# A decoder block's first tile: input weights loaded without waiting for the convolution's taps, and taps copied inside SBUF

## The chip, the cores and the metric

One Trainium2 chip, eight cores. Each core runs the same program on one of eight batch entries and nothing is shared between the cores. The time is device microseconds of the slowest core.

## What is computed

A decoder block with two sub-layers. Only the first one, the token mixer, is touched by the change. For one batch entry (`x` is 4096 tokens by 1024 channels):

```python
mod = silu(c) @ w_ada + b_ada
sh1, sc1, g1, sh2, sc2, g2 = split(mod, 6)
h = layer_norm(x) * (1 + sc1) + sh1
a_val, a_gate, u_pool, gate_a, gate_b = split(h @ w_in)       # 512, 512, 512, 1024, 1024 columns
ya = causal_dwconv(a_val * sigmoid(a_gate), w_dw_a, b_dw_a)   # 31 taps, depthwise
ya = silu(layer_norm(ya, ln_a_g, ln_a_b)) @ w_pw_a
yb = (grouped product of causal means of 2, 4, 8, 16 tokens of u_pool) * pool_scale
mix = (sigmoid(gate_a) * ya + sigmoid(gate_b) * yb) @ w_out
x = layer_norm(ALPHA * x + g1 * mix, ln1_g, ln1_b)
# second sub-layer: gated MLP with a 3-tap causal convolution, then a layer norm
```

## The kernel before

The 4096 tokens are cut into eight tiles of 512. Eight passes of the mixer come first, then eight of the MLP. TensorE's program is one list in a fixed order, and so is each other engine's, so an instruction that waits holds up all behind it on its engine.

**TensorE in one mixer tile.** Eight projections (`proj`, L579, eight matmuls each) give the values and gates of the GLU in four chunks; four more give the pool input; `gate(it, j)` (L629) makes two projections for merge gate j, eight gates in all; `conv` (L590) makes the 31-tap convolution for chunk c out of a tile `taps`; `stats` (L603) sums for the layer norm over channels; `unmix_phases` (L615) restores the order of tokens; `branches(it, j)` (L637) makes four matmuls of `w_pw_a` and one of `w_pool`; `transposes(it + 1)` turns the next tile's normalised rows. In tile 0 the order is: 12 projections, `idle_products(16)` (matmuls with no use, L556), conv 0 to 3, gates 0 and 1, stats, gate 2, `idle_products(12)`, unmix, branches 0 and 1, gate 3, branch 2, gate 4, branch 3, gate 5, branch 4, gate 6, branch 5, gate 7, transposes of tile 1, branches 6 and 7. From tile 1 on, gates 0 and 1 stand ahead of the convolution, and the output product `mix_out` of the tile before (L656) stands around stats.

**The taps.** VectorE's `gate_glu` (L1099) writes a GLU chunk into `glu` in SBUF. `store_glu` (L872) issues its copy to the DRAM tensor `glu_d` on ScalarE's DMA queue. SyncE's `load_taps` (L318) waits for that store and issues four loads for each chunk, each into 32 partitions of `taps` with its own shift of the token axis: 256 runs of 536 bytes for each load. `conv` waits for the four loads of its chunk.

**The weights.** GpSimd issues the loads that also cast from float32 to bfloat16: `w_ada` in parts, then fourteen loads of `w_in` (`load_in(m)`, L1367; two projections each, so gate j needs load 6 + j). Loads 0 to 7 are issued at once. In the pool loop of tile 0 GpSimd then waits for all taps of tile 0, and issues load 8, `wpw`, `wpool`, loads 9 to 13 and 2048 KB of `w_ada` for `g1`. `mod_rows` (L537) multiplies by that last one in tile 1, after GLU chunk 1; VectorE adds the bias and folds `g1` into `w_out` (`fold`, L1116) as rows of `w_out` arrive.

**ScalarE and the rest.** `gates` (L884) takes the sigmoid of each gate into one of three slots of `sc`; `gate_products` (L1105, VectorE) multiplies the two branches in place, and GpSimd adds them into `mg`. The rows of tile 1 are loaded by SyncE's `load_front(1, s)` (L279) once gate 1 of tile 0 is done; VectorE's `front_stats` (L1039), ScalarE's `rstd0` and `normalise` (L799, L817) and, after the transposes, `modulate` (L843) make tile 1's input between the branches of tile 0. In every tile, GpSimd's pool sums (L1408) begin from ScalarE's `pool_in` (L878), then come GpSimd's squares of the convolution's output (L1371), VectorE's `presum` (L1125), and `stats`.

Of the kernel before, what the change touches and what calls it, by code (L numbers as in the profile page):

```python
# [61 lines left out]
def build_nc(nt=NT):  # L62
# [24 lines left out]
    glu_d = dmid("glu", [8 * P, PAD + S // 2], BF16)  # L87
# [57 lines left out]
    o_gs, o_r, o_y = take(4096), take(17280), take(8192)  # L145
    glu = at("glu", o_gs, [P, 4, 2, HB], BF16)
# [16 lines left out]

    nrm = (sc[:, 4, :], sc[:, 5, :], at("sq0", o_gs, [P, T])[:, :], at("sq1", o_gs + 2048, [P, T])[:, :])
# [15 lines left out]
    zeros = at("zeros", o_w, [P, 8, PAD], BF16)  # L180
# [21 lines left out]
    q_zero = sig("q_zero", 16)  # L202
    q_glu = [sig("q_glu%d" % c, 16) for c in range(4)]
    q_tap = [sig("q_tap%d" % c, 64) for c in range(4)]
# [25 lines left out]
    v_sum = sig("v_sum", 8)  # L230
# [41 lines left out]
    bank_mod = C[0]  # L272

# [4 lines left out]
    def sync_program(e):  # L278
# [72 lines left out]
        e.wait_ge(*p_set.at(0, 1))  # L351
        e.dma_start(out=glu_d[:, 0:PAD].rearrange("(c p) t -> p c t", p=P), in_=zeros[:, :, :]).then_inc(q_zero.sem, 16)

        for it in range(nt):
# [3 lines left out]
            for c in range(4):  # L358
                load_taps(it, c)
                if it == 1 and c > 0:  # L360
                    load_out_weight(3 + c)
            if it == 0:
                e.wait_ge(*t_g.at(0, 3))
# [11 lines left out]
            if it > 0:  # L375
                for s in range(NSUB):
                    if s == 0:
                        e.wait_ge(q_tap[3].sem, 64 * (it + 1))
                    load_res(it - 1, s)
# [134 lines left out]
    def tensor_program(e):  # L514
# [114 lines left out]
        def gate(it, j):  # L629
            pair = gate_pair[j]  # L630
# [6 lines left out]
        def branches(it, j):  # L637
            bc, bd = branch_pair[j]
# [43 lines left out]
        for it in range(nt):  # L682
            for c in range(4):
# [7 lines left out]
                if it == 1 and c == 1:  # L691
                    mod_rows(2, ada_a, C)
# [25 lines left out]
            gate(it, 2)  # L718
            if it == 0:
                idle_products(12, E[0])  # L720
# [68 lines left out]
    def scalar_program(e):  # L789
# [63 lines left out]
        def conv_out(it, c):  # L853
# [18 lines left out]
        def store_glu(it, c):  # L872
            e.wait_ge(*v_glu.at(it, c))
            e.dma_start(out=glu_d[2 * c * P:(2 * c + 2) * P, PAD + it * HB:PAD + (it + 1) * HB].rearrange(
                "(p w) t -> p w t", w=2), in_=glu[:, c, :, :]).then_inc(
                q_glu[c].sem, 16)
# [30 lines left out]
        for it in range(nt):  # L907
            for c in range(4):
                if it > 0 and c in (0, 2):
                    e.wait_ge(*p_merge.at(it - 1, 5 if c == 0 else 6))  # L910
                e.activation(out=sc[:, sig_slot[c], :], in_=ps[:, glu_pair[c][1], :], func=AF.Sigmoid)._wait_ge(
                    *t_a1.at(it, 2 * c + 1)).then_inc(a_sig.sem, 1)
                if c > 0:
                    store_glu(it, c - 1)
# [5 lines left out]
            store_glu(it, 3)  # L920
# [8 lines left out]
            for h in range(2):  # L929
# [5 lines left out]
                if it > 0:  # L935
                    gates(it, h)
            for c in range(4):
                conv_out(it, c)
            if it == 0:
                gates(it, 0)  # L940
                gates(it, 1)
# [15 lines left out]
            gates(it, 2)  # L957
            if it > 0:
                rstd(a_ln1, it - 1, 0, lnt[:, 1, :], mv1[:, :, 1], rs1[:, :], v_ln1.at(it - 1, 11))
            for j in range(3, KC):  # L960
                gates(it, j)
                if it == 0 and j in (4, 5):
                    for s in (2 * j - 8, 2 * j - 7):
                        normalise(1, s)
                if it == 0 and j in (3, 4):
                    rstd0(1, j - 3)
# [56 lines left out]
    def vector_program(e):  # L1023
# [583 lines left out]
```

## Time and profile before

| | before |
|---|---|
| three runs | 1639.52, 1655.05, 1669.6 us (median 1655.05) |
| profiled execution | 1643.45 us |
| its span, slowest core (core 2) | 1641.9 us |
| TensorE busy | 1569.2 us, 96% |
| VectorE, ScalarE, GpSimd busy | 1235.8, 864.2, 573.5 us |
| SyncE's DMA queue | 107152 packets, 151.71 MB |
| GpSimd's DMA queue | 12832 packets, 38.54 MB |
| ScalarE's DMA queue | 8704 packets, 4.20 MB |

Times in the rows are microseconds from the span's start on core 2. In a timeline row come start, duration, engine, line, operation, output and inputs, and in brackets how long the engine sat idle before it and what ended that. PE is TensorE, DVE VectorE, ACT ScalarE, POOL GpSimd, SP SyncE; ACTq is ScalarE's sequencer issuing a DMA. In the view of DMA queues q0 is GpSimd's queue, q1 SyncE's and q10 ScalarE's; the columns are packets, megabytes, and the time their packets took as a share of all 16 DMA engines over the window.

### The profile page before, as it was taken

To read this page: it belongs to the slowest core of one execution; us is meant where nothing else is said; L and a number is where in the kernel's file an instruction comes from. 1 tells how busy PE (TensorE), PEld (TensorE's weight loads), DVE (VectorE), ACT (ScalarE), POOL (GpSimd) and SP (SyncE) were. 2 spreads that over 40 slices of the span, in tenths; PEclk is the share of its full clock that TensorE was granted. 3 is DMA by queue.
4 is the path that set the end of the run, shared out by engine and by line. 5 is a ranking of instruction groups with operands and counts; after the bars stand their busy time and mean duration, and the time that the engine had idled before them with its cause. 6 is when DMAs were issued, how large, how long until landed. Compare 5 with 4: busy or idle time off the path is not lost.

```text
span 1641.9 us, 24843 instructions; the slowest of 8 cores (1632.4 to 1641.9 us)
## 1 busy us (share of the span) xinstructions
PE 1569.2 (96%) x8554; PEld 740.3 (45%) x8698; DVE 1235.8 (75%) x1775; ACT 864.2 (53%) x1655; POOL 573.5 (35%) x772
## 2 busy tenths in 40 slices
PE   2888899999999999999999999999999999999997
PEld 1434445454545444444444444444444444444443
DVE  2154787878778785898699698697796886985986
ACT  2365628282737364637637357275375374473650
POOL 1141444434343434427215234044053152241340
PEclk9999999999999999999999999999999999999999
DMA  9997656767675756998622212222112221122101
GB/s 177 160 188 191 166 155 131 181 129 179 132 178 126 178 128 157 220 193 204 193 90 91 64 60 83 77 77 71 72 70 71 90 90 52 64 90 65 65 1 64
DMA packets 128812, 196.04 MB, mean 119 GB/s; under 512 B 40112, under 2 KB 81328, under 8 KB 127152
## 3 DMA queue, kind: packets, MB, share of 16 engines
q1 hardware_dynamic: 107152, 151.71, 31.6%
q0 software_dynamic: 12832, 38.54, 15.2%
q10 hardware_dynamic: 8704, 4.20, 0.9%
q8 instruction: 71, 1.16, 0.3%
q14 instruction: 53, 0.43, 0.1%
HBM read 180.47 MB, written 56.14 MB: 144 GB/s over the span
## 4 chain that ended last, share of the span: by engine, by line
PE 76%; DMA 9%; DVE 6%; ACT 3%; issue 2%; SPq 2%; POOL 1%; DVEq 0%; ACTq 0%; POOLq 0%
PE ps L757 32%; PE ps L771 18%; PE ps L584 16%; PE ps L665 5%; PE ps L642 3%; DMA sb_xs<-x 2%; DMA glu<-sb_glu 2%; DMA sb_ada_b<-wada 2%; SPq L327 1%; DMA sb_win<-win 1%; DMA sb_taps<-glu 1%; ACT sb_xb L821 1%; DVE sb_xr L1060 1%; DVE sb_st L1035 1%; PE ps L651 1%
## 5 line engine op out<-in xcount | busy, mean ns | idle before, releaser
L757 PE MATMUL ps<-sb_hT,sb_wup 128*128 128x512 bf16 x2760 | 609.0, 380 | 3.0
L757 PEld LDWEIGHTS ps<-sb_hT,sb_wup 128*128 128x128 bf16 x2816 | 276.0, 98 | 334.5 <-issue 8.8
L584 PE MATMUL ps<-sb_hT,sb_win 128*128 128x512 bf16 x1752 | 396.1, 381 | 8.6 <-DMA sb_win<-win 2.5
L771 PE MATMUL ps<-sb_wdn,sb_gT 128*128 128x512 bf16 x1379 | 303.8, 379 | 2.1 <-POOL sb_gT L1474 0.6
L584 PEld LDWEIGHTS ps<-sb_hT,sb_win 128*128 128x128 bf16 x1792 | 174.3, 98 | 219.0 <-issue 10.4
L1474 POOL TENSOR_TENSOR sb_gT<-sb_yg,sb_sc 128x512 bf16<-128x512 f32 x176 | 224.1, 1275 | 46.5 <-ACT sb_yg L985 46.5
L771 PEld LDWEIGHTS ps<-sb_wdn,sb_gT 128*128 128x128 bf16 x1408 | 137.8, 98 | 166.8 <-issue 1.0
L1463 POOL TENSOR_TENSOR sb_mg<-sb_sc 128x512 bf16<-128x512 f32 x64 | 104.7, 1637 | 260.2 <-DVE sb_sc L1112 260.1
L999 ACT ACTIVATE sb_yg<-ps,sb_cols 128x512 f32<-128x512 f32 x176 | 137.7, 782 | 65.1 <-PE ps L757 64.8
L999 ACT ACTIVATE sb_sc<-ps,sb_cols 128x512 f32<-128x512 f32 x176 | 136.0, 773 | 42.0 <-PE ps L757 30.4
L1279 DVE SCALAR_TENSOR_TENSOR sb_sc<-ps,sb_cols,sb_sc 128x511 f32<-128x511 f32 x176 | 130.9, 744 | 27.4 <-ACT sb_stash L1002 26.4
L1483 POOL TENSOR_TENSOR sb_sc<-sb_sc,sb_carry 128x2 f32<-128x2 f32 x154 | 30.0, 195 | 330.5 <-DVE sb_sc L1282 328.6
L985 ACT ACTIVATE sb_yg<-sb_yg 128x512 f32<-128x512 f32 x176 | 111.1, 631 | 55.7 <-POOL sb_yg L1483 41.4
L1279 DVE SCALAR_TENSOR_TENSOR sb_yg<-ps,sb_cols,sb_yg 128x511 f32<-128x511 f32 x176 | 131.0, 744 | 9.5 <-ACT sb_stash L1002 7.6
L1282 DVE SCALAR_TENSOR_TENSOR sb_sc<-ps,sb_cols,sb_sc 128x510 f32<-128x510 f32 x176 | 131.8, 749 | 6.2
L1282 DVE SCALAR_TENSOR_TENSOR sb_yg<-ps,sb_cols,sb_yg 128x510 f32<-128x510 f32 x176 | 131.8, 749 | 6.2
L1035 DVE BATCH_NORM_STATS2 sb_st<-sb_xr 128x6 f32<-128x512 f32 x184 | 116.5, 675 | 0.5
L665 PE MATMUL ps<-sb_wout,sb_mg 128*128 128x512 bf16 x497 | 111.5, 379 | 2.8 <-DVE sb_wout L1119 1.4
L893 ACT ACTIVATE sb_sc<-ps 128x512 f32<-128x512 f32 x128 | 68.9, 597 | 77.4 <-POOL sb_mg L1463 66.8
L793 ACT ACTIVATE sb_lnt<-sb_mv,sb_eps_t 128x1 f32<-128x1 f32 (+1 forms) x40 | 11.8, 295 | 179.0 <-DVE sb_mv L1319 178.8
L1483 POOL TENSOR_TENSOR sb_yg<-sb_yg,sb_carry 128x2 f32<-128x2 f32 x154 | 30.0, 195 | 206.8 <-DVE sb_yg L1282 206.8
L1058 DVE SCALAR_TENSOR_TENSOR sb_xs<-sb_xs,sb_mv,sb_ln2g 128x1024 f32<-128x1024 f32 x31 | 39.8, 1285 | 68.4 <-ACT sb_rs L794 68.4
(123 smaller groups left out, 1614.7 us busy)
## 6 DMA issues: line engine op xcount, KB each, us to landing
sb_xr<-x SPq DMA_DIRECT2D x64, 512.0 KB, 5.8
sb_xs<-x SPq DMA_DIRECT2D x60, 512.0 KB, 4.0
sb_taps<-glu SPq DMA_DIRECT2D x128, 134.0 KB, 5.6
x<-sb_xr SPq DMA_DIRECT2D x32, 512.0 KB, 3.4
out<-sb_xs SPq DMA_DIRECT2D x31, 512.0 KB, 2.6
wsc<-wff POOLq DMA_DIRECT2D x21, 512.0 KB, 6.7
sb_win<-win POOLq DMA_DIRECT2D x14, 512.0 KB, 34.3
sb_wup<-wsc SPq DMA_DIRECT2D x14, 512.0 KB, 12.8
```

The costliest lines, as they stand in the source:

```text
L584: mm = e.matmul(ps[:, b, :], lhsT=win[:, k, kc, :], rhs=hT[it % 2][:, kc, :], start=(kc == 0), stop=(kc == KC - 1))
L665: mm = e.matmul(ps[:, b, :], lhsT=mg[:, kc, s * P:(s + 1) * P], rhs=wout[:, kc, h * 512:(h + 1) * 512], start=(kc == 0), stop=(kc == KC - 1))
L757: mm = e.matmul(ps[:, b, :], lhsT=wup[n][:, w, kc, :], rhs=hT[0][:, kc, :], start=(kc == 0), stop=(kc == KC - 1))
L771: mm = e.matmul(ps[:, b, :], lhsT=gT[:, n, s * P:(s + 1) * P], rhs=wdn[:, n, h * 512:(h + 1) * 512], start=(n == 0), stop=(n == NFF - 1))
L893: e.activation(out=sc[:, 2 * (j % 3) + w, :], in_=ps[:, pair[w], :], func=AF.Sigmoid)._wait_ge(*t_g.at(it, 2 * j + w)).then_inc(a_gate.sem, 1)
L985: e.activation(out=yg[n % NY], in_=yg[n % NY], func=AF.Gelu_apprx_tanh).then_inc(a_gelu.sem, 1)
L999: e.activation(out=(yv, yg)[w][n % NY], in_=ps[:, b, :], func=AF.Identity, scale=u_col(C_WDWF, 2, ch), bias=cols[:, C_BDWF + ch:C_BDWF + c ...
L1035: e.bn_stats(out=st[:, s, a, :], in_=rows[:, a * 512:(a + 1) * 512]).then_inc(sg.sem, 1)
L1279: e.scalar_tensor_tensor(out=y[:, 1:T], in0=ps[:, b, 0:T - 1], scalar=u_col(C_WDWF, 1, ch), in1=y[:, 1:T], op0=ALU.mult, op1=ALU.add)._wai ...
L1282: e.scalar_tensor_tensor(out=y[:, 2:T], in0=ps[:, b, 0:T - 2], scalar=u_col(C_WDWF, 0, ch), in1=y[:, 2:T], op0=ALU.mult, op1=ALU.add)._wai ...
L1463: e.tensor_tensor(out=mg[:, j, :], in0=sc[:, q, :], in1=sc[:, q + 1, :], op=ALU.add)._wait_ge(*v_gate.at(it, 2 * j + 1)).then_inc(p_merge. ...
L1474: e.tensor_tensor(out=gT[:, n, :], in0=yg[n % NY], in1=yv[n % NY], op=ALU.mult)._wait_ge(*a_gelu.at(it, n)).then_inc(p_g.sem, 1)
```

## The change

- **Weights.** GpSimd issues `load_in` 0 to 10 at once. The wait for the taps of tile 0 is gone: at its old place in the pool loop follow `wpw`, `wpool`, loads 11 to 13 and the part of `w_ada`.
- **Taps.** `glu_d` is gone. `glu` has 16 columns of history ahead of each chunk, filled by a copy on VectorE from `hist`, which a second copy refills after chunk 3. Each chunk's taps are eight copies inside SBUF, each of 128 runs of 536 bytes: four are issued by SyncE (even partitions) and four by ScalarE (odd partitions, `odd_taps`, at the places of `store_glu`). The columns of `w_in` are put in another order on the host to fit.
- **Gates of tile 0.** Gates 0 and 1 stand ahead of the convolution, where the 16 idle products were, gates 2 and 3 after it, gate 4 after stats, followed by 8 idle products; gates 5, 6 and 7 among the branches. Two more slots for them lie in the buffer that tile 1's input uses later (`early`).
- **Tile 1's rows** are loaded once gate 3 is done; `front_stats` of tile 1 comes one gate later in VectorE's list.
- **`mod_rows`** in tile 1 comes after GLU chunk 3, and the folds after it.

```diff
 def load_taps(it, c):
     if it == 0 and c == 0:
-        e.wait_ge(q_zero.sem, 16)
         e.wait_ge(*t_mod.at(3, 0))
     if it > 0:
         e.wait_ge(*t_conv.at(it - 1, c))
-    e.wait_ge(q_glu[c].sem, 16 * (it + 1))
+    if c == 0:
+        e.wait_ge(*v_hist.at(it, 0))
+    e.wait_ge(*v_glu.at(it, c))
     for j in range(4):
-        x0 = it * HB + PAD - 12 - j
-        e.dma_start(out=taps[32 * j:32 * j + 32, 8 * c:8 * c + 8, :],
-                    in_=glu_d[2 * c * P:(2 * c + 2) * P, x0:x0 + 268].rearrange("(g p) t -> p g t", g=8)).then_inc(
-            q_tap[c].sem, 16)
+        e.dma_start(out=taps[32 * j:32 * j + 32:2, 8 * c:8 * c + 8, :],
+                    in_=glu[:, c, 0, 4 - j:272 - j]).then_inc(q_tap[c].sem, 16)
...
-def store_glu(it, c):
+def odd_taps(it, c):
...
     e.wait_ge(*v_glu.at(it, c))
-    e.dma_start(out=glu_d[...], in_=glu[:, c, :, :]).then_inc(q_glu[c].sem, 16)
+    for j in range(4):
+        e.dma_start(out=taps[32 * j + 1:32 * j + 32:2, 8 * c:8 * c + 8, :],
+                    in_=glu[:, c, 1, 4 - j:272 - j]).then_inc(q_tap[c].sem, 16)
...
 # GpSimd
-for m in range(8):
+for m in range(11):
     load_in(m)
...
 if it == 0 and g == 1:
-    for c in range(4):
-        e.wait_ge(q_tap[c].sem, 64)
-    load_in(8)
     e.dma_start(out=wpw[:, :, :].rearrange("p c d -> p (c d)"), in_=wpw_d).then_inc(q_wpw.sem, 16)
     e.dma_start(out=wpool[:, :], in_=wpool_d).then_inc(q_wpool.sem, 16)
-    for m in range(9, 14):
+    for m in range(11, 14):
         load_in(m)
...
 # TensorE
-    if it == 1 and c == 1:
+    if it == 1 and c == 3:
         mod_rows(2, ada_a, C)
...
-if it > 0:
-    gate(it, 0)
-    gate(it, 1)
-else:
-    idle_products(16, E[0])
+gate(it, 0)
+gate(it, 1)
 for c in range(4):
     conv(it, c, conv_bank[c])
 if it == 0:
-    gate(it, 0)
-    gate(it, 1)
+    gate(it, 2)
+    gate(it, 3)
...
-gate(it, 2)
+gate(it, 2 if it > 0 else 4)
 if it == 0:
-    idle_products(12, E[0])
+    idle_products(8, E[0])
...
 # VectorE, ahead of GLU chunk 0 and after GLU chunk 3
+e.tensor_copy(out=glu[:, :, :, 0:PAD], in_=hist[:, :, :, :])._wait_ge(*t_a1.at(it, 0)).then_inc(v_hist.sem, 1)
...
+    e.tensor_copy(out=hist[:, :, :, :], in_=glu[:, :, :, HB:HB + PAD])._wait_ge(*v_glu.at(it, 3)).then_inc(v_hist.sem, 1)
```

## Rows read from the trace of the kernel before

**Rows 1.** PE timeline, from conv 3 of tile 0 to the start of tile 1.

```profile
78.52 1.51 PE L597 MATMUL ps<-sb_taps,sb_wt 128*32 128x256 bf16 x32 [0.72 <-DMA sb_taps<-glu]
...
97.89 1.02 PE L642 MATMUL ps<-sb_zT,sb_wpw 128*128 128x512 bf16 x4 [0.90 <-DMA sb_wpool<-wpool]
...
102.67 3.75 PE L584 MATMUL ps<-sb_hT,sb_win 128*128 128x512 bf16 x10 [2.46 <-DMA sb_win<-win]
...
112.33 1.03 PE L642 MATMUL ps<-sb_zT,sb_wpw 128*128 128x512 bf16 x4
...
113.41 3.62 PE L584 MATMUL ps<-sb_hT,sb_win 128*128 128x512 bf16 x16
...
127.70 1.99 PE L572 MATMUL ps<-sb_identb,sb_xb 128*128 128x128 bf16 x32 [0.66 <-ACT sb_sc L893]
...
134.40 8.62 PE L584 MATMUL ps<-sb_hT,sb_win 128*128 128x512 bf16 x32
```

**Rows 2.** DMA queues from 38 to 129 us (columns as told above).

```profile
q0 software_dynamic: 2424, 10.65, 73.3%
q1 hardware_dynamic: 4991, 4.55, 22.2%
```

**Rows 3.** DMA queues from 55 to 62 us.

```profile
q0 software_dynamic: 302, 1.11, 93.5%
q10 hardware_dynamic: 297, 0.14, 10.1%
```

**Rows 4.** DMA queues from 96 to 108 us.

```profile
q0 software_dynamic: 362, 1.32, 66.9%
q1 hardware_dynamic: 361, 1.34, 36.0%
```

**Rows 5.** DMA queues from 67 to 77 us.

```profile
q1 hardware_dynamic: 3609, 1.82, 102.7%
```

**Rows 6.** DVE timeline, GLU chunk 0 of tile 0.

```profile
47.49 0.69 DVE L1102 TENSOR_TENSOR sb_glu<-ps,sb_sc 128x512 bf16<-128x512 f32 x1 [6.58 <-ACT sb_sc L911]
```

**Rows 7.** DMA queues from 38 to 53 us.

```profile
q0 software_dynamic: 686, 2.51, 103.4%
```

**Rows 8.** DMA queues from 85 to 91 us.

```profile
q0 software_dynamic: 105, 0.82, 98.8%
```

**Rows 9.** DMA queues from 116 to 123 us.

```profile
q0 software_dynamic: 75, 1.11, 94.7%
```

**Rows 10.** Windows: busy time by engine, then granted clock, DMA share, GB/s.

```profile
103.40:106.80 3.40, 3.18 (x9) 1.23 (x9) 0.00 (x0) 0.60 (x1) 0.91 (x1) 0.50 1.00 230
```

**Rows 11.** DVE and ACT timelines, the chain from gate products 2 to tile 1.

```profile
108.87 0.69 DVE L1109 TENSOR_TENSOR sb_sc<-ps,sb_sc 128x512 f32<-128x512 f32 x1 [6.71 <-PE ps L642]
...
125.99 2.05 ACT L893 ACTIVATE sb_sc<-ps 128x512 f32<-128x512 f32 x4
128.34 5.46 ACT L849 ACTIVATE sb_hT<-ps,sb_modcols 128x512 bf16<-128x512 bf16 x8 [0.30 <-PE ps L572]
```

**Rows 12.** Waits of PE from 134.4 to 224.4 us: total, times, longest.

```profile
PE ps L608 <- DVE sb_sc L1145: 2.0, 1, 2.0
PE ps L597 <- DMA sb_taps<-glu: 1.6, 1, 1.6
PE ps L665 <- DVE sb_wout L1119: 1.4, 1, 1.4
PE ps L584 <- DVE sb_g1b L1183: 1.1, 1, 1.1
```

**Rows 13.** Waits of PE from 224 to 730 us.

```profile
PE ps L597 <- DMA sb_taps<-glu: 2.4, 4, 1.1
```

**Rows 14.** ACT, POOL and PE timelines, tile 3.

```profile
318.21 0.52 ACTq L874 DMA_DIRECT2D glu<-sb_glu  x1
...
337.64 2.48 POOL L1378 TENSOR_TENSOR sb_sq<-sb_yb 128x512 f32<-128x512 f32 x2 [0.68 <-ACT sb_yb L859]
...
345.31 0.70 PE L608 MATMUL ps<-sb_sc,sb_ones_f 128*128 128x256 f32 x2 [0.17 <-DVE sb_sc L1145]
```

More of the change, by code:

```diff
@@ L201, in build_nc @@
     q_x2 = [sig("q_x2_%d" % i, 16) for i in range(2)]
-    q_zero = sig("q_zero", 16)
-    q_glu = [sig("q_glu%d" % c, 16) for c in range(4)]
-    q_tap = [sig("q_tap%d" % c, 64) for c in range(4)]
+    q_tap = [sig("q_tap%d" % c, 128) for c in range(4)]
     q_x1 = [sig("q_x1_%d" % s, 16) for s in range(NSUB)]
@@ L272, in build_nc, with slot_sig, pair_g, pair_b @@
     bank_mod = C[0]
+    def slot_sig(it, c):
+        return (sig_slot_second if it == 1 else sig_slot)[c]
+    def pair_g(it, j):
+        return (gate_pair_first if it == 0 else gate_pair)[j]
+    def pair_b(it, j):
+        return (branch_pair_first if it == 0 else branch_pair)[j]
+    def gate_rows(it, j, w):
+        slot = gate_slot_first[j] if it == 0 else j % 3
+        return sc[:, 2 * slot + w, :] if slot < 3 else early[:, 2 * (slot - 3) + w, :]
     def pair_o(it, s):
@@ L359, in sync_program @@
                 load_taps(it, c)
-                if it == 1 and c > 0:
-                    load_out_weight(3 + c)
+            if it == 1:
+                for kc in range(4, 7):
+                    load_out_weight(kc)
             if it == 0:
-                e.wait_ge(*t_g.at(0, 3))
+                e.wait_ge(*t_g.at(0, 7))
                 for s in range(NSUB):
@@ L934, in scalar_program @@
                         normalise(it + 1, s)
-                if it > 0:
-                    gates(it, h)
+                gates(it, h)
             for c in range(4):
@@ L939, in scalar_program @@
             if it == 0:
-                gates(it, 0)
-                gates(it, 1)
+                gates(it, 2)
+                gates(it, 3)
             else:
@@ L956, in scalar_program @@
                     *t_perm.at(it, c)).then_inc(a_zt.sem, 1)
-            gates(it, 2)
+            gates(it, 2 if it > 0 else 4)
             if it > 0:
                 rstd(a_ln1, it - 1, 0, lnt[:, 1, :], mv1[:, :, 1], rs1[:, :], v_ln1.at(it - 1, 11))
-            for j in range(3, KC):
+            for j in range(3 if it > 0 else 5, KC):
                 gates(it, j)
-                if it == 0 and j in (4, 5):
-                    for s in (2 * j - 8, 2 * j - 7):
+                if it == 0 and j in (6, 7):
+                    for s in (2 * j - 12, 2 * j - 11):
                         normalise(1, s)
-                if it == 0 and j in (3, 4):
-                    rstd0(1, j - 3)
+                if it == 0 and j in (5, 6):
+                    rstd0(1, j - 5)
                 if it == 0 and j == 7:
@@ L1179, in vector_program @@
                 shift0(2, 0)
+            gate_glu(it, 2)
+            if 1 < it < last:
+                front_stats(ahead, 0)
+            gate_glu(it, 3)
+            if it < last:
+                e.wait_ge(*v_hist.at(it, 0))
+                e.tensor_copy(out=hist[:, :, :, :], in_=glu[:, :, :, HB:HB + PAD])._wait_ge(*v_glu.at(it, 3)).then_inc(
+                    v_hist.sem, 1)
+            if it == 1:
                 e.wait_ge(*t_mod.at(4, 0))
@@ L1185, in vector_program @@
                 e.wait_ge(*v_row.at(0, 1))
-            gate_glu(it, 2)
-            if 1 < it < last:
-                front_stats(ahead, 0)
-            if it == 1:
                 fold(0)
-            gate_glu(it, 3)
-            if it == 1:
                 fold(1)
@@ L1565, in _prep_shared @@
         order += [12 + j, 20 + j]
-    win = np.ascontiguousarray(np.concatenate([chunk_cols(w_in[0], n) for n in order], axis=1))
+    by_group = np.arange(P).reshape(8, 16).T.ravel()
+    w_mix = w_in[0].copy()
+    w_mix[:, :8 * P] = w_in[0][:, :8 * P].reshape(D, 8, P)[:, :, by_group].reshape(D, 8 * P)
+    win = np.ascontiguousarray(np.concatenate([chunk_cols(w_mix, n) for n in order], axis=1))
     wout = np.ascontiguousarray(w_out[0].reshape(KC, P, D).transpose(1, 0, 2).reshape(P, KC * D))
```

104 lines of the change are left out of this document (58 added, 46 removed).

## The prediction

> **What bounds the kernel now.** I read the profile's first part first: TensorE is busy 96% of the span, so a gain must come from a stretch in which it isn't. The granted clock, the slices and the chain of waits all put those stretches at the start: in the chain, the first 135 us are mostly DMA steps, while tiles 2 to 7 are matmuls back to back. In TensorE's timeline of tile 0 conv 3 waits for taps, the first branch for `wpool`, gate 3 for `w_in` [rows 1], and runs of idle products fill other gaps.
>
> Then I read the DMA queues over the same stretch. From 38 to 129 us the packets of q0 and q1 alone take 73.3 + 22.2 = 95.5% of the 16 engines' time [rows 2]. So the wait that GpSimd makes for the taps leaves the DMA engines idle for at most 4 us of 91: while the weights wait, the taps use them. The weights can't be much faster as a whole; the change only chooses who goes first.
>
> **How the queues share.** This decides the case. From 55 to 62 us `w_in` (q0) and the GLU stores (q10) both have work pending: 302 packets of the one, 297 of the other, though a packet of the first is some eight times larger [rows 3]. From 96 to 108 us `w_in` against the loads of `x`, of equal size: 362 to 361 [rows 4]. So each queue gets one packet for one packet of the other, whatever its size. A small packet costs little and waits for a big one.
>
> The Trainium skill ("DMA: Bandwidth & Descriptors", Queues, rings and completion order) says too that an engine goes round its queues at packet granularity, but with packets of typically 9 to 17 descriptors. Were the runs of 512 bytes bundled so, q10 would have moved about as many bytes as q0, not 0.14 MB against 1.11 [rows 3]; the trace disagrees on the bundle. If taps are bundled after all, the first rival below holds.
>
> **The taps under the weights.** Before, a taps load is 256 runs of 536 bytes, and 3,609 packets carry 1.82 MB [rows 5], so 272 packets each; a new copy has half the runs, 144 packets (128 and 16 that signal). Sixteen such copies on SyncE's queue and sixteen on ScalarE's are 2,304 packets for each. The first GLU chunk is written by 47.5 + 0.7 = 48.2 us [rows 6]. I allow 5 us from there until SyncE's packets move, 53 us, and 2 more for ScalarE's, whose issues stand behind the next sigmoid; the end hardly depends on it, as 1 us is worth 40 packets, or 0.1 us once q0 is empty.
>
> The weights' side in packets: alone q0 makes 686 in 15 us, 45.7 per us [rows 7]; 2.51 MB of 512 KB loads is 143 packets a load. With one queue beside it 302 / 7 = 43.1 [rows 3], so with two I take 40.5.
> - 38 to 53 us: 4.8 of the eleven first loads. The other 6.2 are 888 packets, 21.9 us: to 74.9.
> - `wpw`, 1024 KB: 105 packets in 6 us at 137 GB/s [rows 8] give 134 packets in 7.7 us, 8.2 with the small ones between: to 83.1. `wpool`, a quarter of it, 2 us, 136 packets: to 85.
> - loads 11 to 13: 429 packets, 10.6 us: to 95.7.
> - `w_ada`, 2048 KB: 75 packets in 7 us at 161 GB/s [rows 9]: 139 packets, 13.0 us, 13.6 with the small ones: to 109.3.
>
> GpSimd issues all of it by about 70 us with nothing to wait for, so q0 never runs dry. That is 1,726 turns. SyncE's taps have moved 1,726 of 2,304 by then, ScalarE's, 80 fewer, 1,646. The 1,236 left go at 361 per us [rows 5], 3.4 us: 112.7, and a good microsecond to land. **Conv 3 starts at 114 us in place of 78.5 [rows 1]: +35.5.** Chunk 2 too (1,728 packets a queue) is only complete as q0 ends. Bounds: if the taps got nothing beside q0, it would end at its own pace by 104.5 and they would need 4,608 / 361 = 12.8 us more: +40. At the other end, shared by bytes, there is no loss (first rival).
>
> **From conv 3 to tile 1.** Order and waits from conv 3 to the first branch stay; gates 2 and 3 take the place of gates 0 and 1. TensorE idles for most of 72 to 114 us. Before, after idles of 2.46 us and less, the clock was granted at 0.50 (the 1.2 GHz level) for 103.4 to 106.8 us, in which nine matmuls ran [rows 1, 10]; sixteen need 3.5 us at full clock, so such a stretch costs 1.5 us. I take 2 after the long idle. The wait for `wpool` (0.90) goes.
>
> From the first branch to tile 1 it was 134.4 - 97.9 = 36.5 us [rows 1]. Now branches 0 to 3 and gates 5 and 6 come first, 4 x 1.08 + 2 x 3.5 = 11.3 us (a branch 113.41 - 112.33, a gate the row after). Then the chain of tile 1's rows starts at gate products 3 as it did at 2: stats, two table loads, normalising, transposes, 127.7 - 108.9 = 18.8 us, less two gates' sigmoids (2.05) that no longer stand before the transposes, and from the transposes' start to the end of `modulate` 6.1 us, of which TensorE overlaps the last 1.5 with the projection [rows 1, 11]: 21.4. Together 32.7, 3.8 less than before. Gate 7, branches 4 and 5 hide in it. Tile 1's rows load on idle DMA engines, ahead of their use.
>
> So tile 1 starts 35.5 + 2 - 0.9 - 3.8 = 32.8 us later.
>
> **Tile 1.** Its waits were 1.1 (bank of `mod_rows`), 1.6 (taps), 1.4 (last fold), 2.0 (stats) [rows 12], 6.1 in all. `mod_rows` after chunk 3 has 4 projections before its bank is used again: 1.1 gone. Taps need no trip through DRAM: 1.6 gone. `w_out` loads 4 to 7 no longer stand between taps in SyncE's list, but the folds start later: half of 3.4. Sum -4.4; I take -4 (ends 0 and -6).
>
> **Tiles 2 to 7.** Taps waited 2.4 us over four tiles [rows 13]; that goes. Against it ScalarE issues 16 DMAs a tile in place of 4, 0.52 us each on its sequencer [rows 14], 2.1 us behind each GLU chunk. Behind them wait the next sigmoid and `pool_in`, for which GpSimd's pool sums wait, then its squares, then stats. I followed tile 3 through: `pool_in` 0 and 1 come 1.7 and 2.1 us late, 2 and 3 are late already for TensorE's sake; gaps in the pool chain and 0.68 us before the squares [rows 14] swallow all but some 0.7 us. Two small copies on VectorE, not in the trace (nothing to 0.4 us each, by a 128x256 operation's 0.42), I put at 0.2 each. Stats already waits 0.17 us for this chain [rows 14], so about 1 us passes to TensorE in each of six tiles: +6 - 2.4, rounded +4 (ends -2 and +9). The MLP passes are not touched.
>
> **Sum.** 1643.45 + 32.8 - 4 + 4 = 1676 us, against the profiled execution. That one lies 12 us under the median of the three runs, near their lowest; I put 4 us on for that: 1680.
>
> **Rivals.**
> 1. *Taps move in bundles, or by bytes, beside the weights.* Then they take some 12.8 us of the engines, as above, whenever they come. Load 9, 5.2 loads after 53 us, lands near 53 + 16.3 + 12.8 + 1 = 83 us, gate 3 runs till 88 and stats stands where it did; load 12, behind `wpw` and the rows of `x`, holds gate 6 to about 107, and tile 1 starts within 1 us of before. With tile 1 and the rest: 1640 to 1645, no change. Against it: 302 to 297, and 362 to 361 [rows 3, 4]; for it, that neither stretch has copies inside SBUF. 0.15. (For it speaks as well the rule of the Trainium skill cited above.)
> 2. *SyncE's and ScalarE's queues share one turn.* The trace shows no three queues pending at length. Then some 863 of 2,304 have moved on each when q0 ends near 107, and 2,880 are left, 8 us: conv 3 at 116 to 117 and 1683 by the same sum, up to 1690 with a longer stretch at 0.50. 0.10.
> 3. *The weights are early enough for TensorE*, the taps too (GLU chunks land as fast as on idle engines): then gates follow each other from 64 us, conv 3 ends near 75 in place of 80, the first branch comes at 97.9 - 5 - 0.9 = 92, tile 1 at 92 + 32.7 = 125, and the time is about 1633. It needs DMA time that isn't there [rows 2]. 0.05, and even so it stays within 2% but for a measurement's scatter.
> 4. *The forecast*, 0.70.
>
> **How the numbers follow.** 2% of the time before, 33 us, is about what a measurement of this kernel can tell from no change, and the forecast's shift of 33 us lies on that line. Its own range, with the taps' +40 as the upper bound and as much less below, the ends of tile 1 and tiles 2 to 7, and the clock, is 1663 to 1698. Half of cases 4 and 2 come out slower by over 2%, and a little more for rival 2, which lies beyond the line: 0.42. Rival 1, the other half and most of rival 3 are within: 0.55. Faster keeps 0.03, out of rival 3. The range goes down to the first rival's upper side to leave out no more than 2 in 10: 1642 to 1700.
>
> **What would show it.** Right: packets of q0, q1 and q10 in like numbers from 55 to 95 us; TensorE idle before conv 1, 2 and 3, conv 3 at 110 to 118 us, waiting for taps; gates 2 to 7 without a wait for `w_in`; clock 0.50 around conv 3; tile 1 from about 167 us; in tiles 2 to 7 no wait for taps, and stats waiting about a microsecond for VectorE. Wrong: if q1 and q10 move several packets for one of q0, conv 3 comes before 90 us, and gate 6 or 7 waits for `w_in` instead.

## The result

| | before | changed |
|---|---|---|
| four runs each, median | 1660.59 us (1639.52 to 1669.6) | 1682.15 us (1669.77 to 1685.8) |
| ratio | | 1.0224 [1.0183, 1.0265] |
| profiled execution, slowest core (core 2) | 1641.9 us | 1681.8 us |
| core 7, which has no long stretch of low clock (experiment 7) | 1639.7 us | 1662.7 us |
| conv 3 of tile 0, core 2 | 78.5 us | 80.7 us |
| tile 1 starts, core 2 / core 7 | 134.4 / 132.4 us | 140.2 / 138.4 us |
| tiles 2 to 7, core 2 / core 7 | 479.0 / 477.6 us | 502.3 / 498.9 us |

The ratio is of fast executions alone and so not the quotient of the two medians, 1.013: two of the kernel before, 1666.13 and 1669.6 us, lie over 1.5% above its fastest and don't count. The changed kernel is slower; whether by more than 2% stays undecided, as the interval holds 1.02.

The number on record, 1680, lies 2 us from the median, but the time isn't where the prediction put it. On core 7 the 23.0 us are tile 0 +6.0, tile 1 -3.0, tiles 2 to 7 +21.3, and the MLP passes -1.3. On core 2, the slowest, tile 1 is 12.0 us longer instead, in a stretch of low clock (experiment 7), and its sum is +5.8 + 12.0 + 23.3 - 1.2 = +39.9. The prediction had +32.8 in tile 0, -4 in tile 1 and +4 in tiles 2 to 7.

### The profile page after: what moved, and what is told of

It reads as the page before. It is cut to its first block, busy times and chain, and to the rows that moved or that the text cites. A ratio compares the mean times of both kernels' runs of the same rounds, so it can differ in the third digit from the quotient of the medians.

```text
span 1681.8 us, 25120 instructions; the slowest of 8 cores (1662.7 to 1681.8 us)
## 1 busy us (share of the span) xinstructions
PE 1606.3 (96%) x8678; PEld 749.3 (45%) x8678; DVE 1235.2 (73%) x1790; ACT 863.8 (51%) x1655; POOL 574.6 (34%) x772
## 4 chain that ended last, share of the span: by engine, by line
PE 71%; DVE 9%; POOL 6%; DMA 5%; ACTq 4%; issue 3%; ACT 1%; SPq 0%; POOLq 0%; DVEq 0%
PE ps L768 32%; PE ps L782 18%; PE ps L598 13%; POOL sb_window L1436 4%; ACTq L893 4%; PE ps L679 3%; PE ps L656 3%; DMA sb_xs<-x 2%; DMA sb_ada_b<-wada 2%; DVE sb_xr L1079 1%; DVE sb_st L1054 1%; DVE sb_pooledT L1170 1%; DVE sb_xr L1077 1%; DVE sb_sc L1128 1%; DVE sb_sc L1131 1%
## 5 line engine op out<-in xcount | busy, mean ns | idle before, releaser
L598 PE MATMUL ps<-sb_hT,sb_win 128*128 128x512 bf16 x1792 | 414.5, 391 | 1.8 <-DVE sb_sc L1128 1.8
L598 PEld LDWEIGHTS ps<-sb_hT,sb_win 128*128 128x128 bf16 x1792 | 177.8, 100 | 225.9 <-issue 53.0
L679 PE MATMUL ps<-sb_wout,sb_mg 128*128 128x512 bf16 x512 | 121.0, 397 | 0.7 <-POOL sb_mg L1486 0.6
L1436 POOL TENSOR_TENSOR sb_window<-sb_ub 128x526 f32<-128x526 f32 x32 | 36.0, 1126 | 174.7 <-ACT sb_ub L899 158.9
```

Source lines behind the costliest of these rows:

```text
L598: mm = e.matmul(ps[:, b, :], lhsT=win[:, k, kc, :], rhs=hT[it % 2][:, kc, :], start=(kc == 0), stop=(kc == KC - 1))
L679: mm = e.matmul(ps[:, b, :], lhsT=mg[:, kc, s * P:(s + 1) * P], rhs=wout[:, kc, h * 512:(h + 1) * 512], start=(kc == 0), stop=(kc == KC - 1))
L1436: e.tensor_tensor(out=dst[:, lo:T + 15], in0=a[:, lo:T + 15], in1=a[:, lo - sh:T + 15 - sh], op=ALU.add).then_inc(p_win.sem, 1)
```

## The profile after

From the page: the span, the busy time, and the two lines of the chain of waits.

```profile
span 1681.8 us, 25120 instructions; the slowest of 8 cores (1662.7 to 1681.8 us)
PE 1606.3 (96%) x8678; PEld 749.3 (45%) x8678; DVE 1235.2 (73%) x1790; ACT 863.8 (51%) x1655; POOL 574.6 (34%) x772
PE 71%; DVE 9%; POOL 6%; DMA 5%; ACTq 4%; issue 3%; ACT 1%; SPq 0%; POOLq 0%; DVEq 0%
PE ps L768 32%; PE ps L782 18%; PE ps L598 13%; POOL sb_window L1436 4%; ACTq L893 4%; PE ps L679 3%; PE ps L656 3%; DMA sb_xs<-x 2%; DMA sb_ada_b<-wada 2%; DVE sb_xr L1079 1%; DVE sb_st L1054 1%; DVE sb_pooledT L1170 1%; DVE sb_xr L1077 1%; DVE sb_sc L1128 1%; DVE sb_sc L1131 1%
```

L893 is ScalarE issuing the odd copies, L1436 GpSimd's pool sums, L1170 VectorE's end of each. In the kernel before, all of POOL held 1% of this chain and ACTq 0%; now it is 6% and 4%.

**Tile 0.** DMA queues on core 2, columns as in [rows 3], first from 55 to 71 us, then from 73 to 79 us:

```profile
q0 software_dynamic: 718, 2.61, 87.8%
q1 hardware_dynamic: 724, 0.35, 10.6%
q10 hardware_dynamic: 683, 0.33, 7.3%
...
q10 hardware_dynamic: 1292, 0.61, 52.7%
q1 hardware_dynamic: 1219, 0.58, 52.4%
q0 software_dynamic: 32, 0.21, 18.7%
```

While all three have work each gets one packet in turn, as forecast, three queues as well as two. Equal numbers alone could also come of equal bundles; the order of the records shows single ones. On core 2 a run of SyncE's starts at 60.495 us, one of ScalarE's at 60.532, one of the weights at 60.557, and the next three at 60.861, 60.898 and 60.923; most of the weights' records there start so, 20 to 30 ns behind one of ScalarE's. But from 73 us the weights' queue is nearly empty, and the taps move at (1292 + 1219) / 6 = 419 packets per us. Why it is empty stands in the timelines of ScalarE and GpSimd, core 2:

```profile
51.23 3.70 ACTq L893 DMA_DIRECT2D sb_taps<-sb_glu  x4
58.35 6.23 ACTq L893 DMA_DIRECT2D sb_taps<-sb_glu  x4
64.76 7.48 ACTq L893 DMA_DIRECT2D sb_taps<-sb_glu  x4
72.28 1.57 ACT L899 ACTIVATE sb_ub<-ps 128x512 f32<-128x512 f32 x3 [7.00 <-issue]
73.14 1.06 POOL L1436 TENSOR_TENSOR sb_window<-sb_ub 128x526 f32<-128x526 f32 x1 [5.31 <-ACT sb_ub L899]
75.35 0.59 POOL L1440 DMA_DIRECT2D sb_wpw<-wpw  x1
```

Four issues take up to 7.48 us, not the 2.1 of four times [rows 14]'s 0.52. One by one, ScalarE's first ten took 0.55 to 1.16 us, the next four 2.21 to 2.73, and the last two, from 70.25 us on, as the weights' queue ran out, 0.96 and 1.00. So the price rose with what stood in the queue; that the queue was full, and its engine waited for room, is the likely reading, which no run tests by itself. The pool inputs stand behind them, GpSimd's second pool sum behind these, and the issue of `wpw` and all later weights behind that, at 75.35 us. TensorE from conv 3 on, answering to [rows 1]:

```profile
80.72 1.80 PE L611 MATMUL ps<-sb_taps,sb_wt 128*32 128x256 bf16 x32 [0.28 <-DMA sb_taps<-sb_glu]
100.36 1.79 PE L656 MATMUL ps<-sb_zT,sb_wpw 128*128 128x512 bf16 x4
129.16 0.37 PE L586 MATMUL ps<-sb_identb,sb_xb 128*128 128x128 bf16 x2 [7.58 <-ACT sb_sc L913]
140.24 5.16 PE L598 MATMUL ps<-sb_hT,sb_win 128*128 128x512 bf16 x14 [1.77 <-DVE sb_sc L1128]
```

**Tiles 2 to 7.** TensorE's waits on core 7 from 235 to 700 us, answering to [rows 13]; then ScalarE and GpSimd in tile 3 of that core, which starts at 310.1 us:

```profile
PE ps L622 <- DVE sb_sc L1164: 12.2, 6, 2.1
PE ps L586 <- ACT sb_xb L832: 4.1, 7, 0.9
```

```profile
321.30 2.47 ACTq L893 DMA_DIRECT2D sb_taps<-sb_glu  x4
323.88 0.60 ACT L931 ACTIVATE sb_sc<-ps 128x512 f32<-128x512 f32 x1 [6.02 <-DVE sb_glu L1121]
326.86 3.35 ACTq L893 DMA_DIRECT2D sb_taps<-sb_glu  x4
330.31 0.60 ACT L899 ACTIVATE sb_ub<-ps 128x512 f32<-128x512 f32 x1 [2.99 <-PE ps L598]
331.05 1.06 POOL L1436 TENSOR_TENSOR sb_window<-sb_ub 128x526 f32<-128x526 f32 x1 [11.88 <-ACT sb_ub L899]
```

No wait for taps is left. In its place statistics wait for VectorE (L1164, the sums before `stats`), 2.0 us in each of six tiles, and transposes for ScalarE. An issue of a copy takes 0.62 to 0.84 us here. The first pool sum starts 21.0 us after the tile. In the kernel before on that core, where tile 3 starts at 304.43 us, it is 16.5, and statistics hardly wait:

```profile
320.96 1.06 POOL L1408 TENSOR_TENSOR sb_window<-sb_ub 128x526 f32<-128x526 f32 x1 [7.46 <-ACT sb_ub L881]
```

```profile
PE ps L608 <- DVE sb_sc L1145: 0.5, 3, 0.2
```

VectorE's two small copies are not the cause: they take 0.20 us each, and GLU chunk 0 is begun 10.4 us after the tile's start, 10.3 before.

**Tile 1.** TensorE's waits on core 7 from 139 to 232 us, answering to [rows 12]:

```profile
PE ps L679 <- DVE sb_wout L1138: 5.0, 2, 3.4
```

The taps' wait (5.3 us on this core before) and `mod_rows`' (0.9) are gone, and the output product waits for the folds of `w_out`.

## The experiments

Ratios are to the kernel before on the same chip, whose medians there were 1649.72, 1651.21 and 1649.47 us in the three series.

**1. What if the weights' queue doesn't run dry?** GpSimd issues the later weights right behind load 10, ahead of the pool loop.

```
-        in the pool loop of tile 0:
-            wpw, wpool, load_in(11..13), load_ada(2, 0)
+        behind load_in(0..10), ahead of all pool sums:
+            wpw, wpool, load_in(11..13), load_ada(2, 0)
```

> GpSimd issues wpw, wpool, w_in loads 11 to 13 and the last part of w_ada right behind load 10, before the pool sums, so that its queue has work from 38 us on without a gap. Theory (one packet for one): in the changed kernel the taps of tile 0 came at 81 us because q0 ran empty from 73 to 78 us, GpSimd being late; the queues share by packets. Then here the taps stay behind the weights: conv 3 of tile 0 at 106 to 116 us, tile 1 starts at 155 to 168 us, 18 to 28 us later than in the changed kernel, ratio to before 1.030 to 1.045. Rival (taps get a larger share once more of them wait, or the weights are slowed): conv 3 by 90 us and a ratio as in the changed kernel, 1.015 to 1.027.

Measured: ratio 1.0369 [1.0325, 1.0413]. DMA queues from 55 to 95 us and TensorE's convolutions, core 2:

```profile
q0 software_dynamic: 1586, 6.37, 90.7%
q1 hardware_dynamic: 1558, 0.75, 9.1%
q10 hardware_dynamic: 1460, 0.70, 6.2%
```

```profile
86.95 1.90 PE L611 MATMUL ps<-sb_taps,sb_wt 128*32 128x256 bf16 x32 [12.41 <-DMA sb_taps<-sb_glu]
108.32 3.65 PE L611 MATMUL ps<-sb_taps,sb_wt 128*32 128x256 bf16 x64 [19.47 <-DMA sb_taps<-sb_glu]
```

The second row is conv 2 and 3, so conv 3 starts at 110 us. Tile 1 starts at 166 to 168 us, 33.1 us later than before on core 2 (167.5 - 134.4), where the prediction had 32.8. So the one-for-one turns and the late convolution are confirmed: it is this kernel's tile 0 that the prediction costed. That the two sums agree to 0.3 us is chance: conv 3 comes 4 us ahead of the forecast, and the stretch from the first branch (129.2 us) to tile 1 takes 38.3 us in place of 32.7.

**2. Few issues on ScalarE.** The changed kernel with the taps through DRAM as before: a store per chunk on ScalarE, sixteen loads on SyncE, no small copies on VectorE.

```
-            e.dma_start(out=taps[32 * j + 1:32 * j + 32:2, 8 * c:8 * c + 8, :],
-                        in_=glu[:, c, 1, 4 - j:272 - j]).then_inc(q_tap[c].sem, 16)
+            e.dma_start(out=glu_d[...], in_=glu[:, c, :, PAD:PAD + HB]).then_inc(q_glu[c].sem, 16)
```

> The changed kernel with the taps through DRAM as before (4 stores on ScalarE and 16 loads on SyncE a tile, no small copies on VectorE); gates, the early w_in loads and the late rows of w_ada stay. Issue theory: tiles 2 to 6 last 79.4 to 80.4 us again. Tile 0 by the one-for-one turns: ScalarE has 4 issues there, so GpSimd issues the rest of the weights by 66 us and its queue doesn't run dry; SyncE's 4,352 taps packets get about 1,700 turns until that queue ends near 107 us, the other 2,650 take 7.3 us, conv 3 at 105 to 118 us, tile 1 at 162 to 175 us, ratio 1.016 to 1.028. Rival for tile 0 (the weights come late here too): conv 3 before 95 us and ratio 1.000 to 1.010. Rival for tiles 2 to 7 (another part of the change makes the loss): 82 to 85 us.

Measured: ratio 1.0254 [1.0231, 1.0278]. DMA queues from 75 to 107 us, then SyncE's sixteen issues, GpSimd's of `wpw`, and conv 0 and 3, core 5:

```profile
q0 software_dynamic: 884, 4.77, 93.0%
q1 hardware_dynamic: 880, 0.44, 8.3%
```

```profile
64.21 50.05 SPq L347 DMA_DIRECT2D sb_taps<-glu  x16
66.04 0.59 POOL L1430 DMA_DIRECT2D sb_wpw<-wpw  x1
109.35 1.90 PE L618 MATMUL ps<-sb_taps,sb_wt 128*32 128x256 bf16 x32 [36.74 <-DMA sb_taps<-glu]
119.76 1.90 PE L618 MATMUL ps<-sb_taps,sb_wt 128*32 128x256 bf16 x32 [0.22 <-DMA sb_taps<-glu]
```

With four issues on ScalarE the pool inputs are on time, GpSimd issues `wpw` at 66.04 us and not at 75.35, the queue isn't dry, and the taps starve: TensorE waits 36.7 us for chunk 0, and conv 3 comes at 118 to 120.5 (expected up to 118). Tile 1 starts at 175 to 179 us (expected 162 to 175). Tiles 2 to 6 last 79.5 to 80.8 us on all cores, so all that they lost came with the new path of the taps, not with the gates or `mod_rows`.

**3. Who issues the copies?** First SyncE issues all thirty-two in tiles 1 to 7, and ScalarE none:

```
+            if it > 0:
+                for j in range(4):
+                    e.dma_start(out=taps[32 * j + 1:32 * j + 32:2, 8 * c:8 * c + 8, :],
+                                in_=glu[:, c, 1, 4 - j:272 - j]).then_inc(q_tap[c].sem, 16)
```

> From tile 1 on SyncE issues all eight copies of a chunk's taps; ScalarE issues copies in tile 0 alone. Theory (issue): the changed kernel's tiles 2 to 7 last 82 to 85 us in place of 79.5 because ScalarE's 16 issues a tile hold up pool_in, with it GpSimd's pool sums and squares, and stats. Then here pool_in comes with TensorE's projections again, no wait of stats over 0.5 us stays, and tiles 2 to 6 last 80 to 82.5 us (SyncE's 32 issues at some 0.65 us take 21 us, so conv 3 may wait for taps by up to 3 us). MLP starts 10 to 18 us earlier than in the changed kernel, ratio to before 1.002 to 1.012. Rival (copies): the copies inside SBUF themselves, or the history copies on VectorE, slow the tile; then tiles 2 to 6 stay at 82 to 85 us and the ratio at 1.015 to 1.025.

Then it takes the odd copies of chunks 2 and 3 only:

```
-            if it > 0:
+            if it > 0 and c > 1:
```

> In tiles 1 to 7 SyncE issues the odd copies of chunks 2 and 3 as well (24 copies a tile), ScalarE those of chunks 0 and 1 alone (8). Issue theory (what tiles 2 to 7 lose is the time that an engine's sequencer spends on issuing): ScalarE has 11.3 us from the first GLU chunk to its last pool input, five activations of 3.6 us and now 5.2 us of issues in place of 10.4, so the pool inputs are on time again, and SyncE needs some 17 us, so the last taps land just before their convolution; tiles 2 to 6 last 80 to 82 us in place of 82 to 85, ratio 1.003 to 1.010. Rival (the copies themselves or VectorE's two small ones cost it, whoever issues): 82 to 85 us as in the changed kernel, ratio 1.010 to 1.018.

Then, with that split, ScalarE's eight issues come one sigmoid later:

```
-                if c > 0:
-                    odd_taps(it, c - 1)
+                if it == 0 and c > 0:
+                    odd_taps(it, c - 1)
+                if it > 0 and c > 1:
+                    odd_taps(it, c - 2)
```

> As the 24 to 8 split, and in tiles 1 to 7 ScalarE issues the odd copies of chunk 0 behind the sigmoid of chunk 2 (not 1), those of chunk 1 behind the sigmoid of chunk 3 (not 2). Issue theory (the sigmoids that stand behind issues make the GLU chunks, the pool inputs and so the statistics late): GpSimd's first pool sum comes 16.5 to 17.5 us after the start of the tile (18.4 with the split alone, 16.6 in the kernel before), statistics wait at most 0.5 us, tiles 2 to 6 last 79.6 to 81.2 us, and the ratio is 1.005 to 1.011, of which tile 0 is some 6 us. Rival (taps that land late behind SyncE's 24 issues, or VectorE's two copies, are what is left): tiles 2 to 6 stay at 81.8 to 84 us, ratio 1.012 to 1.015.

And more issues without copies inside SBUF: the kernel before, with three idle DMAs of 32 KB behind each GLU store.

```
+            if it > 0:
+                for j in range(3):
+                    n = 12 * it + 3 * c + j
+                    e.dma_start(out=spare_d[n * P:(n + 1) * P, :], in_=identb[:, 0:128])
```

> The kernel before, with three more DMAs behind each GLU store on ScalarE in tiles 1 to 7 (32 KB from a constant tile to a scratch place that nobody reads; 16 issues a tile in place of 4). Only issues are added; taps still go through DRAM. Issue theory: tiles 2 to 6 last 82 to 84.5 us in place of 79.6, statistics wait for VectorE again, ratio 1.008 to 1.015. Rival (the SBUF copies or VectorE's copies make the loss): tiles stay at 79.5 to 80.5 us, ratio 0.999 to 1.003.

Pool sums and waits (from 235 to 700 us) are those of core 7, the lengths of tiles 2 to 6 those of all cores:

| kernel | issues a tile, ScalarE + SyncE's taps | first and second pool sum after the start of tile 3 | TensorE waits for statistics / taps | tiles 2 to 6 | ratio |
|---|---|---|---|---|---|
| before | 4 + 16 | 16.5, 19.5 us | 0.5 / 0 us | 79.5 to 80.7 us | |
| changed | 16 + 16 | 21.0, 24.0 | 12.2 / 0 | 82.0 to 85.9 | 1.0224 [1.0183, 1.0265] |
| all on SyncE | 0 + 32 | 16.5, 19.8 | 0 / 26.8 | 85.6 to 88.7 | 1.0353 [1.0339, 1.0367] |
| split 24 to 8 | 8 + 24 | 17.7, 22.7 | 8.3 / 3.2 | 81.9 to 86.8 | 1.0132 [1.0109, 1.0155] |
| sigmoids ahead | 8 + 24 | 17.5, 19.8 | 0 / 6.6 | 79.6 to 84.2 | 1.0112 [1.0088, 1.0137] |
| before, 12 more issues | 16 + 16 | 18.8, 21.5 | 4.7 / 6.3 | 80.7 to 84.7 | 1.0089 [1.0058, 1.0121] |

The waits of the first, then of the sigmoids ahead:

```profile
PE ps L615 <- DMA sb_taps<-sb_glu: 26.8, 9, 6.2
```

```profile
PE ps L615 <- DMA sb_taps<-sb_glu: 6.6, 6, 1.9
```

Two of these four missed their forecast outright, and the other two in the length of some tiles. With all copies on SyncE I expected 80 to 82.5 us a tile: the statistics' wait did go, but thirty-two issues run from 340.52 to 362.95 us, and the convolutions wait for taps instead. It is the issues that are late and not the copies: one lands 2.1 us behind its issue in the median, and conv 3 starts at 364.58 us. The split alone didn't bring the tiles to 80 to 82 either, and by its numbers the rival held. The run after it shows why: the sigmoids of GLU chunks 2 and 3 stood behind issues that wait for VectorE, and the pool inputs behind these. With the sigmoids ahead the second pool sum is on time again (19.8 us), the wait for statistics is gone, and 24 of the 40 tiles last 79.6 to 80.8 us (forecast 79.6 to 81.2 for all); what is left is late taps. Twelve more issues in the kernel before make the statistics wait as well (4.7 us), and the taps, whose stores now stand behind other issues (6.3 us). They are cheaper (1.61 us for three) and on core 7 tiles 2 to 7 lose 10.7 us in place of 21.3; their 32 KB each are moved too, which this run doesn't hold apart. So the loss is time on the issuing engines, dearer for copies inside SBUF, and these splits moved it and didn't remove it: fewer on ScalarE meant later taps on SyncE.

In some tiles part of the loss is the clock. On core 7 of the changed kernel the statistics of tiles 3 and 4 wait alike (2.12 and 2.11 us); after the first wait 32 matmuls took 8.76 us and the tile 85.1, after the second 7.07 and 82.3. The granted clock behind the first (window from 356 to 359.4 us, PEclk the third column from the end):

```profile
356.00:359.40 3.40, 3.40 (x10) 1.23 (x9) 3.19 (x7) 2.91 (x5) 0.00 (x0) 0.53 0.96 200
```

That is near the level of 1.2 GHz, as in [rows 10].

**4. Tile 0 without the early weights.** The changed kernel, but loads 8 to 10 wait for the taps again; then the same with the taps through DRAM as well, so that the gates, the later rows of tile 1 and the late `mod_rows` are left.

```
-        for m in range(11):
+        for m in range(8):
...
+                    for c in range(4):
+                        e.wait_ge(q_tap[c].sem, 128)
+                    for m in range(8, 11):
+                        load_in(m)
```

> The changed kernel, but GpSimd issues loads 0 to 7 at first and waits for tile 0's taps before load 8, as before the change. Theory (DMA engines are the bound of tile 0): q0's last load ends within 4 us of the changed kernel's, gates 2 and 3 wait for their weights instead, and tile 1 starts 0 to 6 us later; ratio to before 1.018 to 1.030. Rival (the early weights are worth something): tile 1 starts more than 8 us later than in the changed kernel.

> What is left when the copies and the early loads are both undone: taps through DRAM, w_in loads 8 to 10 waiting for them as before; the gates in the extra slots and the late rows of w_ada stay. Theory that the tail takes back what the gates give: conv 3 at 76 to 80 us, the first branch at 97 to 99, 37 to 38 us from there to tile 1 as in the changed kernel (34.5 to 36.5 before), tile 1 at 133 to 137 us, tiles 2 to 6 at 79.5 to 79.8, ratio 0.999 to 1.004. Rival (two gates, 7 us of TensorE, moved into idle time come off the end): tile 1 at 125 to 128 us, ratio 0.993 to 0.997.

Measured: 1.0173 [1.016, 1.0186] and 1.0068 [1.0056, 1.0081]. In the first, conv 3 starts at 74.4 to 77.2 us, 5 us ahead of the changed kernel, and tile 1 at 136 to 142 us, where it was: the first gate behind the convolution now needs load 8. TensorE in the first run, core 2:

```profile
82.41 9.89 PE L598 MATMUL ps<-sb_hT,sb_win 128*128 128x512 bf16 x32 [6.74 <-DMA sb_win<-win]
131.10 0.37 PE L586 MATMUL ps<-sb_identb,sb_xb 128*128 128x128 bf16 x2 [10.26 <-ACT sb_sc L913]
```

So the weights' order and the wait before the taps are worth little by themselves: what conv 3 gains, the first gate behind it pays. The ratio lies just under the theory's range, tile 1 where the theory had it. But its reason, that DMA engines bound tile 0, doesn't hold for the tile's end. The last load of weights was to end within 4 us of the changed kernel's; on core 2 the last packet of that queue before tile 1 starts at 125.2 us, in the changed kernel at 112.2 and in the kernel before at 131.0. So the weights of the changed kernel are all in 19 us earlier than before and its tile 1 is later all the same: it starts 37 to 40 us behind the first branch in both kernels with the change, 33 to 37 before. In the second run conv 3 is at 77 to 81 us, but the first gate behind it waits 5.8 us for load 8 (core 7) and tile 1 comes at 142 to 146 us. Both forecasts for it missed: here gates 2 and 3 can't take the place of gates 0 and 1 behind the convolution unless their weights come earlier.

**5. The rows of tile 1.** As the last one, but VectorE takes their statistics behind gate products 2 and 3 again, and the shifts one gate earlier too.

```
-                if it == 0 and j in (3, 4):
-                    front_stats(1, 2 * j - 6)
+                if it == 0 and j in (2, 3):
+                    front_stats(1, 2 * j - 4)
```

> As the run with the gates alone, but VectorE takes the statistics of tile 1's rows behind gate products 2 and 3, as in the kernel before (the change put them behind 3 and 4), and the shifts with them. Theory (TensorE's wait before the transposes is the chain of those rows): it shrinks from 8.8 us to 3.5 to 5, tile 1 comes 3 to 5 us earlier than in that run, at 129 to 133 us, ratio 0.996 to 1.000. Rival (ScalarE's table loads and sigmoids between the rows, or the bank that gate products 7 still read, hold tile 1 anyway): tile 1 within 1.5 us of that run, same ratio.

Measured: 1.0075 [1.0061, 1.0088]; tile 1 at 144 to 148 us. TensorE's wait before the transposes grew to 11.5 us (8.9 in the run before it, core 7). VectorE, core 7:

```profile
127.94 1.28 DVE L1054 BATCH_NORM_STATS2 sb_st<-sb_xr 128x6 f32<-128x512 f32 x2 [6.91 <-DMA sb_xr<-x]
```

The last of the four blocks of rows of `x` isn't there: SyncE issues these loads at 94.97 us, behind gate 3, and at 87.87 in the kernel before on that core. The forecast missed: in that kernel the rows' loads hold up the chain. In the changed kernel they go out at 90.19 us, and the statistics start right behind gate products 3 with no wait for them, so there the order of the list does; an earlier place with earlier loads wasn't tried.

**6. `mod_rows` alone.** The kernel before with `mod_rows` behind GLU chunk 3, and what goes with it: the folds behind that chunk, and `w_out` loads 4 to 6 behind all taps in SyncE's list.

```
-                if it == 1 and c == 1:
+                if it == 1 and c == 3:
                     mod_rows(2, ada_a, C)
```

> The kernel before with one part of the change alone: mod_rows in tile 1 after GLU chunk 3, the folds after it, w_out loads 4 to 6 after all taps in SyncE's list. Theory: tile 1's waits for the bank (1.1 us), the last fold (1.4) and stats (2.0) go, so tile 1 lasts 3 to 4.5 us less and the ratio to before is 0.997 to 0.999. Rival: GpSimd's pool sums hold stats at the same place, only the first wait goes, and the ratio is 0.999 to 1.001.

Measured: 1.0011 [1.0002, 1.002], tile 1 90.6 us on core 2 and 90.0 before (89.6 to 94.8 on the eight cores, 88.3 to 92.5 before). TensorE's waits there from 134 to 228 us, answering to [rows 12]:

```profile
PE ps L666 <- DVE sb_wout L1120: 5.4, 2, 5.1
```

The waits for the bank, the taps and the statistics are gone; the output product waits 5.4 us for the folds in place of 1.4. The folds move back with `mod_rows`. The rival had the number, but not the cause: the statistics don't wait.

**7. The changed kernel once more**, on another chip.

> The changed kernel as it is, beside the others on one chip. If the granted clock of 0.81 on cores 2 and 3 (from 87 to 248 us of the profiled execution) belongs to that chip: no core shows 0.81 before 740 us, the cores end within 10 us of each other at mean clocks of 0.98 to 0.99, and the ratio is 1.010 to 1.016 (tile 0 some 5 us, tiles 2 to 7 some 21 us, tile 1 back 3 us). If it belongs to the kernel: two cores of one die at a mean clock near 0.97 again, 15 us behind the rest, and a ratio of 1.020 to 1.026.

Measured: 1.0218 [1.0089, 1.0348], and neither forecast. In the first profile cores 2 and 3 run at a granted clock of 0.81 from about 87 to 248 us. This window of core 2 shows it (columns: the busy time of PE, PEld, DVE, ACT and POOL, then the clock, DMA share and GB/s; its mean of 0.79 holds stretches at 0.50). A gate takes 4.38 us there in place of 3.62.

```profile
87.00:248.00 161.00, 148.05 (x723) 65.88 (x722) 93.52 (x145) 81.16 (x124) 51.70 (x42) 0.79 0.57 140
```

Three of the first four executions had such cores; the one without took 1669.77 us. On the other chip one execution had such cores, in two pairs, and took 1695.28 us, and one had none and took 1677.37; the ratio rests on these two. So it isn't the first chip's alone, and without it the changed kernel is slower as well. The profile of the kernel before shows the same 0.81 for 5 to 15 us from about 751 us, on all eight cores. Whether the change makes the long stretch likelier stays open.

## Why the prediction was near, and where its steps failed

- **The turns of the queues: right.** 718, 724 and 683 packets in 16 us; rival 2 (one turn for both hardware queues) falls. Rival 1 falls too. The rule it leaned on, of the Trainium skill ("DMA: Bandwidth & Descriptors", Queues, rings and completion order), has packets of typically 9 to 17 descriptors; 724 records that moved 0.35 MB are some 480 bytes each, and the three queues' records follow each other one by one, so the trace shows one run a turn, and the measurement decides. The queue of weights, which did run dry, still ended near its timetable: its last packet starts at 112.2 us, forecast 109.3. Rival 3 falls: conv 3 came at 80.7 us, not near 75, and tile 1 at 138 to 140, not 125.
- **"GpSimd issues all of it by about 70 us with nothing to wait for, so q0 never runs dry": wrong.** This is the step that failed. GpSimd's issues stand behind its second pool sum, which waits for a pool input that stands behind ScalarE's issues. The prediction counted that chain in tiles 2 to 7, at 0.52 us an issue, and put it at nothing in tile 0. Behind a busy queue four issues took up to 7.48 us, the pool sum began at 73.14 us and GpSimd's issue came at 75.35. From 73 us on the taps had the engines nearly to themselves, and conv 3 came at 80.7 us, not at 114: the new path held up its own rival. Experiments 1 and 2 bring back the late convolution (110 and 119 us) as soon as GpSimd is on time.
- **From the first branch to tile 1: 39.9 us on core 2, 38.2 on core 7, forecast 32.7.** On core 7 the transposes start 27.6 us behind the first branch (forecast 28.1), so that chain was about right. Missed were the 10.6 us from there to tile 1, forecast 4.6: behind their first two matmuls the transposes wait 2.0 us for normalised rows, and tile 1's first projection waits 2.15 for gate products 7, which read banks A now (E before), where tile 1's first GLU chunk goes.
- **Tile 1: forecast -4.** The six cores without the low clock took 89.5 to 91.4 us, and the eight took 88.3 to 92.5 before: nothing. What the taps and `mod_rows` gave the folds took: on core 7 TensorE waited 5.3 and 0.9 us for them before, and 5.0 us for the folds now.
- **Tiles 2 to 7: the mechanism right, the size wrong.** Forecast +1 us a tile by way of the pool inputs, bounds up to +9 in all; measured +21.3. The first pool input was put 1.7 us late and its sum came 4.4 late: issues of 0.62 to 0.84 us, three sets of them and two sigmoids in a row. And a wait of 2 us can cost as much again in the clock, as on core 7 in tile 3 and not in tile 4 (85.1 and 82.3 us).
- **The low clock on cores 2 and 3** was not in the sum. On the core that sets the time tile 1 took 101.9 us, 10 to 12 longer than on the six cores without it.

So the number is near by luck. Against the forecast, core 2 had -27 us in tile 0, +19 in tiles 2 to 7, +16 in tile 1, most of it the low clock, and -1 in the MLP passes: errors of up to 27 us that add up to 7. None of the kernels tried beats the one before.

## What to carry to other kernels

An issue of a DMA is work of the engine that issues it: count each one in that engine's list, at its own price, and ask what stands behind it. Behind a loaded queue the price rose here from 0.55 us to 2.73, and an engine off the critical path came onto it. Where DMA engines have no time to spare, taking away one wait chooses who waits instead; follow the next issue in each engine's list before calling any queue busy throughout.

## Not expected of the hardware

- The price of one issue: 0.52 us for a store to DRAM, 0.62 to 0.84 for a copy inside SBUF, up to 2.73 for such a copy beside a loaded queue of weights, and 0.3 to 12.9 for SyncE's loads in experiment 2 (44.9 of the 50.05 us are issues, most of the rest a wait for a store).
- Two hardware queues got a turn each beside GpSimd's. The Trainium skill ("DMA: Bandwidth & Descriptors", Issuing engines are not separate DMA queues) says that issuing from several engines at once only saves sequencer time, which is usually small beside the transfer. Here a second queue had a second share of the turns, and in tiles 2 to 7 the sequencer's time was most of the loss, so the measurement decides.
- Two equal waits of 2.1 us on one core were followed once by 3.4 us at a granted clock of 0.53 and once by full clock.
